# One decoder layer in fp32 on one core: a weight sum of the down projection made by GpSimd in place of VectorE

**Trace summary.** The page is one execution under the profiler, slowest core; times in us unless marked ns, Lnnn a source line. Parts: engine busy times, 40 slices in busy tenths (PEclk is TensorE's granted clock), DMA queues, the critical chain, the costliest instruction groups (busy, mean ns, idle before and its releaser), DMA issues.

```text
span 1115.4 us, 14031 instructions
## 1 busy us (share of the span) xinstructions
PE 1102.0 (99%) x5157; PEld 921.0 (83%) x5157; DVE 728.7 (65%) x871; ACT 544.9 (49%) x653; POOL 41.6 (4%) x66
## 2 busy tenths in 40 slices
PE   8999999999999999999999999999999999999996
PEld 7898889888888888888888888888888888888885
DVE  5456867698656555555555645555555799898895
ACT  6455545555445453444444434434444556656553
POOL 2700000000010000000000000000000000000000
PEclk9999999999999999999999999999999999999999
DMA  8665646565556666666666666666666656666663
GB/s 278 208 200 170 182 131 181 152 171 155 184 198 206 183 187 194 188 186 198 185 197 186 185 195 187 182 195 188 189 186 188 206 192 212 202 200 208 202 220 112
DMA packets 110059, 211.10 MB, mean 189 GB/s; under 512 B 6844, under 2 KB 11008, under 8 KB 109632
## 3 DMA queue, kind: packets, MB, share of 16 engines
q1 hardware_dynamic: 108960, 205.75, 60.8%
q0 software_dynamic: 1056, 4.77, 1.2%
HBM read 208.40 MB, written 2.10 MB: 189 GB/s over the span
## 4 chain that ended last, share of the span: by engine, by line
PE 96%; DVE 2%; DMA 1%; ACT 0%; issue 0%; SPq 0%; POOL 0%; ACTq 0%; POOLq 0%; DVEq 0%
PE acc L1187 24%; PE acc L1188 24%; PE acc L1189 24%; PE acc L1472 5%; PE acc L1474 5%; PE acc L1473 5%; PE mx L1179 2%; PE mx L1472 1%; PE mx L1474 1%; PE mx L1473 1%; PE mx L1358 1%; PE mx L1264 1%; DMA tok<-in_x 1%; DVE w_lo L1061 1%; DVE x L1049 0%
## 5 line engine op out<-in xcount | busy, mean ns | idle before, releaser
L658 DVE TENSOR_TENSOR w_lo<-raw,w_hi 128x1024 fp32r<-128x1024 f32 (+2 forms) x304 | 362.4, 1198 | 326.4 <-ACT w_hi L399 326.2
L399 ACT ACTIVATE w_hi<-raw 128x1024 fp32r<-128x1024 f32 (+2 forms) x304 | 314.4, 1039 | 397.3 <-PE acc L1189 387.6
L1187 PE MATMUL acc<-w_hi,hT_hi 128*128 128x512 f32 (+2 forms) x1084 | 418.5, 386 | 0.0
L1188 PE MATMUL acc<-w_lo,hT_hi 128*128 128x512 f32 (+2 forms) x1084 | 415.3, 383 | 0.0
L1189 PE MATMUL acc<-w_hi,hT_lo 128*128 128x512 f32 (+2 forms) x1084 | 415.3, 383 | 0.0
L1189 PEld LDWEIGHTS acc<-w_hi,hT_lo 128*128 128x128 f32 x1084 | 203.5, 188 | 40.1
L1187 PEld LDWEIGHTS acc<-w_hi,hT_hi 128*128 128x128 f32 x1084 | 203.6, 188 | 39.6 <-ACT tok L424 0.4
L1188 PEld LDWEIGHTS acc<-w_lo,hT_hi 128*128 128x128 f32 x1084 | 203.6, 188 | 38.7
L600 ACT ACTIVATE w_hi<-raw 128x1024 fp32r<-128x1024 f32 x88 | 83.2, 969 | 34.3 <-PE acc L1474 17.9
L1061 DVE TENSOR_TENSOR w_lo<-raw,w_hi 128x1024 fp32r<-128x1024 f32 x88 | 94.5, 1111 | 7.8 <-ACT w_hi L600 5.7
L1474 PE MATMUL acc<-w_hi,actT_lo 128*128 128x512 f32 x250 | 97.3, 389 | 0.0
(11 more groups left out here) (245 smaller groups left out, 828.4 us busy)
## 6 DMA issues: line engine op xcount, KB each, us to landing
raw<-in_w_gu SPq DMA_DIRECT2D x176, 512.0 KB, 3.7
raw<-in_w_down SPq DMA_DIRECT2D x88, 512.0 KB, 4.4
raw<-in_w_in SPq DMA_DIRECT2D x80, 512.0 KB, 4.0
raw<-in_w_out SPq DMA_DIRECT2D x32, 512.0 KB, 4.0
raw<-in_w_in SPq DMA_DIRECT2D x8, 272.0 KB, 2.8
raw<-in_w_in SPq DMA_DIRECT2D x8, 264.0 KB, 2.8
tok<-in_x SPq DMA_DIRECT2D x8, 256.0 KB, 7.4
x<-in_x POOLq DMA_DIRECT2D x2, 1024.0 KB, 9.3
```

The lines of the kernel that those rows point to most:

```text
L399: act.activation(w_hi[:, slot, 0:UC * width], raw[:, slot, 0:UC * width], ACT.Copy)\
L658: dve.tensor_tensor(w_lo[:, slot, 0:UC * width], raw[:, slot, 0:UC * width], w_hi[:, slot, 0:UC * width].bitcast(F32), ALU.subtract).then_ ...
L1187: pe.matmul(o, hi[:, c + i, tb], wh, start=first and i == 0, stop=False)
L1188: pe.matmul(o, hi[:, c + i, tb], wl, start=False, stop=False)
```

**Old kernel.**

| | before |
|---|---|
| time of the profiled execution | 1117.11 us |
| its span | 1115.4 us |
| TensorE matmul (PE) busy | 1102.0 us, 99% |
| VectorE (DVE) busy | 728.7 us, 65% |
| ScalarE (ACT) busy | 544.9 us, 49% |
| GpSimd (POOL) busy | 41.6 us, 4% |
| granted TensorE clock | 0.996 of full |
| DMA of one `w_down` piece, 512 KB, issue to landing, median | 4.4 us |

**Task.**

```python
D_MODEL = 2048; BATCH = 1; SEQ = 256; DEPTH = 1
D_FF = -(-8 * D_MODEL // 768) * 256                  # 5632

def hybrid_layer(x, norm_mix, w_in, ..., w_out, norm_ffn, w_gu, w_down):
    h = rms_norm(x, norm_mix)
    proj = h @ w_in
    ...
    mix = jnp.concatenate([out_a, out_b, out_c], axis=-1)
    x = x + mix @ w_out
    hf = rms_norm(x, norm_ffn)
    gate, up = jnp.split(hf @ w_gu, 2, axis=-1)
    return x + (jax.nn.silu(gate) * up) @ w_down

def reference(x, ..., norm_final):
    x = hybrid_layer(x, ...)
    return rms_norm(x, norm_final)
```

**Patch.** GpSimd makes the first sum (`gate_s`) of every group, 18 in all, once both loaded pieces are there and the `w_lo` of the last group's `gate_s` is made. VectorE keeps the two sums that follow and waits for GpSimd's through the semaphore that was there. Because `gate_s` is also scratch at the end of the first half, GpSimd waits in the second half for a new semaphore that the last of those additions signals.

```diff
@@ block.gpsimd
+            def weight_sums(q, earlier, second_half):
+
+                a = q % R
+                if earlier is None:
+                    pool.wait_ge(sem("act_ready"), 2 * NG_FF)
+                else:
+                    pool.wait_ge(lo_ready, earlier + 3)
+                if second_half:
+                    pool.wait_ge(sem("sums_folded"), 1)
+                pool.wait_ge(loaded[a], 16 * (q // R + 1))
+                pool.wait_ge(loaded[a + 1], 16 * (q // R + 1))
+                pool.tensor_tensor(gate_s[:, :, :], raw[:, a + 1, :].rearrange("p (k n) -> p k n", k=UC),
+                                   raw[:, a:a + 2, 0:GW], ALU.subtract).then_inc(sem("w_sums"), 1)
+
             pool.wait_ge(unit_used, U_DN)
             pool.dma_start(nf_row[:, :], norm_final.partition_broadcast(P)).then_inc(sem("nf_loaded"), 16)
+            earlier = None
+            for kind, half, k, q, v in DOWN:
+                if kind == "seven":
+                    weight_sums(q, earlier, half == 1)
+                    earlier = v
@@ block.vector
             def weight_sums(q, made, earlier):
 
                 a = q % R
-                if earlier is None:
-                    dve.wait_ge(sem("act_ready"), 2 * NG_FF)
-                else:
+                if earlier is not None:
                     dve.wait_ge(lo_ready, earlier + 4)
-                dve.wait_ge(loaded[a], 16 * (q // R + 1))
-                dve.wait_ge(loaded[a + 1], 16 * (q // R + 1))
-                dve.tensor_tensor(gate_s[:, :, :], raw[:, a + 1, :].rearrange("p (k n) -> p k n", k=UC),
-                                  raw[:, a:a + 2, 0:GW], ALU.subtract).then_inc(sem("w_sums"), 1)
                 dve.wait_ge(sem("actT_psum"), NG_FF)
                 dve.wait_ge(sem("w_sums"), made - 1)
                 step(dve.tensor_tensor(act_tok[:, 0, :], raw[:, a + 1, GW:2 * GW], gate_s[:, 0, :], ALU.subtract))
@@ fold_sums
-                step(dve.tensor_tensor(x[1][1], x[1][1], t7, ALU.add))
                 settle()
+                dve.tensor_tensor(x[1][1], x[1][1], t7, ALU.add).then_inc(sem("sums_folded"), 1)
+                dve.wait_ge(sem("sums_folded"), half + 1)
```

**Estimate beforehand.** TensorE was taken to set the pace. If SBUF reads clash, 1.1 us more a group makes 20 us; the spare 13.1 us hide most, about 7 us remain. Forecast 1123 us, 8 times in 10 between 1116.8 and 1129.

**After the run.** Change in run time: +0.94%.

The changed kernel takes 1128.07 us, the median of 4 runs (1127.01 to 1129.13), against 1117.38 us before on the same chip (4 runs): a ratio of 1.0094, 95% interval 1.0082 to 1.0107, slower by 10.7 us. The profiled execution took 1127.76 us, with a span of 1126.0 us.

What follows compares the result with a forecast made beforehand.

Steps and rivals of the forecast that it cites:

- TensorE sets the pace, so a lighter VectorE gains nothing: Down projection: TensorE waits for VectorE only 0.7 and 0.5 us, so a lighter VectorE gives back hardly more than 1.2 us.
- GpSimd takes 2.3 us for a sum: Each of 18 moved sums: 2.3 us on GpSimd with two operands, against 1.22 us on VectorE.
- Both pieces land at 1006.4, so GpSimd starts 1.2 us early: Down projection group: GpSimd starts 1.2 us before VectorE's old 1007.64, ending undisturbed near 1008.7, about as before: no loss.
- If the two engines can't both read SBUF, 1.1 us more a group: Down projection: GpSimd's 2.3 us replace 1.2 us in VectorE's order, 20 us in all, about 7 us remaining; chance 60%.
- VectorE's spare 13.1 us: VectorE's waits for ScalarE, in 15 of 18 groups, 0.9 us at most in one, hiding most of the 20 us.
- my 7: Loss in us, over all groups, left of 20 us after the spare 13.1 us, if both engines can't read SBUF.
- The other side, full overlap at 1116.5 us: GpSimd overlaps freely with the pair's w_lo, VectorE's slack removes TensorE's few waits: 1116.5 us; no separate chance given.

**Why the prediction was right in its direction and its range, and off in its mechanism.**

**The main cause of the measured loss.** GpSimd takes 2.40 us for a sum that VectorE made in 1.22 us, and the sum lies in a loop that had about 0.5 us to spare. The loop runs from a landed weight piece over the sum (2.4 us), VectorE's two further sums (1.4 us) and the w_lo of the two pieces (1.75 us) to the next load into the same buffers (4.6 to 5.1 us), with small gaps between: 10.87 us a turn, against 10.2 us that TensorE needs for a group. With VectorE's sum the turn would be an estimated 10.87 - 2.40 + 1.22, about 9.7 us. From the first to the last group of each half, sixteen turns in all, the trace of the changed kernel has 173.9 us and that of the kernel before 163.2 us: the whole loss arises there. On top of the loop GpSimd's reads hold up a VectorE instruction that meets them by 2.2 us, which happened in three groups of the first half (1.49 us became 3.69, 0.42 became 2.62 twice), and GpSimd's own sum was held up too (3.30 us in the first group, 3.53 us in the second half).

**How the 10.7 us divide.** With GpSimd writing zeros for almost the same time (0.06 us less each), and reading nothing, the kernel took 1122.72 us: 4.9 us for the loop alone. With the loads of those pieces halved, so that the loop was short, and GpSimd still reading, it took 1122.8 us (from 1120.87 to 1132.68): about 5 us, but unsteady; it may depend on which w_lo GpSimd's earlier start falls upon, which is not shown, as only the longest of these runs has a trace. With zeros written and loads halved together it took 1117.09 us, the time before. With halved loads and no other change the kernel before took 1117.78 us. So the two account for the loss, each for roughly half; the division isn't sharp, since in the one trace kept a short loop moved GpSimd's sum to where it met the pair's w_lo in every group of the second half, and since up to 1.1 us of what the zeros gave back is their shorter time.

**TensorE sets the pace, so a lighter VectorE gains nothing: right.** In the kernel without both costs VectorE was 20.4 us less busy than before (708.3 us against 728.7), and the time stayed at 1117.09 us against 1117.33 before.

**"GpSimd takes 2.3 us for a sum": right.** It took 2.40 us undisturbed. A GpSimd pass with one operand, scaled to this width, gave only 1.7 us; the rest, for the second operand, had no row behind it. The Trainium skill, "GPSIMD Engine Reference", section 3.1, gives 4497 ns against VectorE's 2293 ns for twice the width, a ratio of 1.96; here it is 2.40 to 1.22, 1.97.

**"Both pieces land at 1006.4, so GpSimd starts 1.2 us early": the step that failed.** I took the landing as fixed, read from the kernel before. But the load is released by VectorE's w_lo, and VectorE's w_lo waits for the sum, so a longer sum moves the landing of the next group. In steady groups GpSimd didn't start early but at the landing, after the pair's w_lo was done (sum at 1014.56, pair's w_lo ended at 1014.26), and VectorE stood idle for 2.4 to 3.2 us in most groups. The forecast put this loop at nothing; it cost 4.9 us alone. With the loads of the kernel before held back until one more w_lo was made, and no work of GpSimd's, the loop was 11.25 us a turn and the kernel took 1138.16 us: the loop alone slows it.

**"If the two engines can't both read SBUF, 1.1 us more a group": a real mechanism in the wrong place.** I had GpSimd's 2.3 us stand in VectorE's order in place of a 1.2 us sum in each group, 20 us in all, of which VectorE's spare 13.1 us were to hide most, so that 7 us remain. In the changed kernel 13 of the 18 sums met no VectorE instruction: most began only when the pair's w_lo was done, because the loop kept them there. Where they did meet in the first half, VectorE lost 2.2 us, close to the 2.3 that I took. All in all the reading cost at most 5.4 us, against my 7. Nor did the spare time hide a meeting in each group: in the second half of the profiled run with halved loads, where every sum met the pair's w_lo, a group took 11.6 us, 1.4 us more than TensorE's 10.2, and not the 0.4 us that my 7 us make of each. The Trainium skill, "SBUF — State Buffer", section "Who interferes with whom", says that a VectorE instruction with two SBUF inputs contends with a GpSimd instruction that reads SBUF, not with one that only writes. The runs agree: the 1280 columns wide subtraction took 3.69 us against a sum, and 1.49 us against memsets; in the kernels with halved loads two w_lo took 4.35 us against a sum, and 2.36 us against memsets.

**The other side, full overlap at 1116.5 us.** It needs a load that lands early and no contention of reads. That kernel, made with half loads and memsets, took 1117.09 us.

The forecast of 1123 us was 5 us short because only one of the two costs was in the sum. That 1128.07 us still lies inside the range, 0.9 us under its upper end, is partly luck: the range was drawn without the loop, which is about half of the loss.

**What to carry to other kernels.**

When a step moves to a slower engine, look for the loop that it lies in, and not only whether the two engines overlap: in a ring of buffers, the time from landing to release and the next load must together stay under the pace of the engine that bounds the kernel. A landing time read from the profile before is no constant if the release of its buffer lies behind the moved step. And check what the helper reads: a GpSimd pass that reads SBUF beside a VectorE that subtracts two SBUF tensors back to back wasn't free here even where the two seemed to overlap.

**What the runs showed of the hardware.**

- A VectorE subtraction of two SBUF tensors that met a GpSimd sum grew by nearly the whole of that sum: 1.49 to 3.69 us, 0.42 to 2.62 us. The other way round, GpSimd's sum took 3.53 us where it began at 1002.79 and VectorE's two w_lo, begun earlier, ran on undisturbed (2.35 us) to 1004.04. With GpSimd's memsets in place of the sum the same subtractions kept their 1.49 and 0.42 us.
- Taking load away made the kernel unsteady: with half loads and GpSimd reading, 7 runs lay between 1120.87 and 1132.68 us, where the changed kernel's 4 runs lay within 2.1 us. I had not expected a shorter load to bring runs longer than the changed kernel itself.
